# Eight-core decoder block: own and neighbour norms placed earlier, first chunk loaded in halves, gate stores ahead of the pair request, branch products started in other banks

**Profiler page.** How to read it: one execution, slowest core, us unless ns; L and a number is a source line. 1 busy time by engine, 2 the same in 40 slices (tenths; PEclk the granted TensorE clock), 3 DMA queues, 4 the chain that set the end, 5 groups by cost and what they waited for, 6 DMA issues and landing times.

```text
span 730.9 us, 12614 instructions; the slowest of 8 cores (709.3 to 730.9 us)
## 1 busy us (share of the span) xinstructions
PE 663.6 (91%) x5092; PEld 634.2 (87%) x5092; DVE 441.2 (60%) x776; ACT 393.1 (54%) x742; POOL 54.2 (7%) x19
## 2 busy tenths in 40 slices
PE   7997998999999958957799999999799998989995
PEld 7967998999999958957698899899699998979995
DVE  4685957877567546265358764455243266877764
ACT  5857356776877654231346555535245486444453
POOL 1000000000000000520205443000000000000000
PEclk9998999999999978987999999978687887899998
DMA  8899856689859989962374645885975443586741
GB/s 243 281 281 274 265 156 159 172 220 258 206 174 273 202 276 274 257 176 65 94 237 134 208 149 152 240 244 123 277 221 156 161 130 116 189 253 252 257 159 57
DMA packets 123029, 146.64 MB, mean 201 GB/s; under 512 B 35351, under 2 KB 107963, under 8 KB 113244
## 3 DMA queue, kind: packets, MB, share of 16 engines
q1 hardware_dynamic: 122972, 145.85, 68.4%
HBM read 115.10 MB, written 30.73 MB: 200 GB/s over the span
## 4 chain that ended last, share of the span: by engine, by line
PE 37%; DVE 23%; ACT 14%; DMA 10%; issue 8%; SPq 6%; POOLq 1%; POOL 1%; DVEq 0%; ACTq 0%
PE bank L1905 10%; PE bank L1906 10%; PE bank L1907 10%; ACT rgh L857 4%; DMA w_raw<-w_all 3%; DVE tmp L1315 2%; DVE v_t L1658 2%; DMA toep<-toep_d 2%; DVE t L1663 2%; ACT sm L964 2%; PE bank L2127 1%; DMA g_in<-gains 1%; ACT L964 1%; SPq L625 1%; DVE ev L1386 1%
## 5 line engine op out<-in xcount | busy, mean ns | idle before, releaser
L1345 DVE TENSOR_TENSOR rgl<-w_raw,rgh 128x2048 fp32r<-128x2048 f32 (+1 forms) x36 | 80.9, 2247 | 92.7 <-ACT rgh L857 92.6
L1905 PE MATMUL bank<-hoh,rgh 128*128 128x256 f32 x416 | 130.7, 314 | 0.0
L1906 PE MATMUL bank<-hol,rgh 128*128 128x256 f32 x416 | 125.3, 301 | 0.0
L1907 PE MATMUL bank<-hoh,rgl 128*128 128x256 f32 x416 | 125.3, 301 | 0.0
L1905 PE MATMUL bank<-h1h,w1h 128*128 128x256 f32 x384 | 111.3, 290 | 5.8 <-DVE w1l L1330 3.9
L857 ACT ACTIVATE rgh<-w_raw 128x2048 fp32r<-128x2048 f32 (+1 forms) x47 | 88.4, 1880 | 41.0 <-PE bank L1907 31.3
L1906 PE MATMUL bank<-h1l,w1h 128*128 128x256 f32 x384 | 109.2, 284 | 0.0
L1907 PE MATMUL bank<-h1h,w1l 128*128 128x256 f32 x384 | 109.1, 284 | 0.0
L1905 PEld LDWEIGHTS bank<-hoh,rgh 128*128 128x128 f32 x416 | 89.6, 215 | 2.8 <-issue 2.4
L1906 PEld LDWEIGHTS bank<-hol,rgh 128*128 128x128 f32 x416 | 89.3, 215 | 1.9 <-issue 1.5
L1907 PEld LDWEIGHTS bank<-hoh,rgl 128*128 128x128 f32 x416 | 89.0, 214 | 0.0
(11 more groups left out here) (360 smaller groups left out, 1554.5 us busy)
## 6 DMA issues: line engine op xcount, KB each, us to landing
w_raw<-w_all SPq DMA_DIRECT2D x50, 1024.0 KB, 6.7
xb<-x_all SPq DMA_DIRECT2D x13, 1024.0 KB, 7.7
xt<-x_tok SPq DMA_DIRECT2D x12, 1024.0 KB, 8.5
u_d<-ev SPq DMA_DIRECT2D x16, 384.0 KB, 8.6
v_u<-u_d SPq DMA_DIRECT2D x48, 128.0 KB
q_d<-stage SPq DMA_DIRECT2D x8, 512.0 KB, 4.7
qraw<-q_d SPq DMA_DIRECT2D x7, 512.0 KB, 9.1
ca_d<-ca SPq DMA_DIRECT2D x8, 384.0 KB, 6.6
```

Source lines behind the costliest of these rows:

```text
L1345: nc.vector.tensor_tensor(lo, w_raw[:, i % 2, :, 0:kt, :], hi.bitcast(F32), ALU.subtract).then_inc(w_lo, 1)
L1905: nc.tensor.matmul(out, ah, bh, start=(start and n == 0), stop=False)
L1906: nc.tensor.matmul(out, ah, bl, start=False, stop=False)
L1907: mm = nc.tensor.matmul(out, al, bh, start=False, stop=(stop and n == len(pairs) - 1))
```

**Old kernel.**

- median of 3 runs: 730.23 us (728.11 to 740.49)
- profiled execution: 732.7 us
- span of its slowest core (core 1): 730.9 us
- spans of the 8 cores: 709.3 to 730.9 us
- busy on core 1: PE 663.6 (91%), PEld 634.2 (87%), DVE 441.2 (60%), ACT 393.1 (54%), POOL 54.2 (7%)
- DMA: 68.4% of 16 engines' time, 201 GB/s
- chain that ended last, by engine: PE 37%, DVE 23%, ACT 14%, DMA 10%, issue 8%, SP queue 6%

**Reference program.**

```
h = rms_norm(x, norm_g);  proj = h @ w_in
u, z_ssm, q, k, v, z_attn, q_mem, z_mem, gate_logits = split(proj)
y  = gelu(s5_ssm(u, ...));  y = y * sigmoid(y @ w_glu + b_glu);  o_ssm = y * silu(z_ssm)
o_attn = dilated_window_attention(q, k, v, rel_bias, ...) * silu(z_attn)   # 3 groups, mixed by lse
o_mem  = softmax(q_mem . k_mem) v_mem * silu(z_mem)     # k_mem, v_mem from rms_norm(mem)
g = sigmoid(gate_logits + b_gate)
merged = g0 * (o_ssm @ w_br_ssm) + g1 * (o_attn @ w_br_attn) + g2 * (o_mem @ w_br_mem)
return rms_norm(x + merged @ w_out, final_norm_g)
```

**Change tried.** Five pieces that don't depend on each other:

1. **First chunk in halves.** The first tokens and the first weight pair are loaded, split and multiplied in two halves of the contraction.
2. **Chunk 0.** The three evictions of the position bias (`brow`) and the products ahead of them leave the `qt` loop for the slots behind it, the store of `bias_d` with them. `split` 1 moves behind the `qt` loop, and the pieces of the `v` weights (`P_V`) into its steps 1 to 4.
3. **Norms.** In `job_slots` the own job starts one chunk earlier (`sq` 8 at the end of chunk 6) and every step of jobs 8 and 9 stands one slot earlier; in `JOB_BEATS` jobs 10 and 11 stand up to one beat earlier. The loads of tokens and pairs in the last chunk follow.
4. **State chunks.** `v_w` gets a semaphore of its own, for which DVE waits instead of PE.
5. **End.** `store_gates` stands ahead of `load_pair` on SP. The first branch beat takes banks 3 to 5 instead of 0 to 2, the second 0 to 2, and so on.

```diff
-        own = {1: ("sq",), 2: ("root",), 3: ("recip",), 4: ("spread",), 5: ("keep", "scale"), 6: ("split",)}
-        prev = {4: ("sq",), 5: ("root",), 6: ("recip",), 7: ("spread", "keep")}
...
+            if chunk == NCORES - 2 and slot == 7:
+                steps.append(("sq", NCORES))
...
+        own = {0: ("root",), 1: ("recip",), 2: ("spread",), 3: ("keep",), 4: ("scale",), 5: ("split",)}
+        prev = {3: ("sq",), 4: ("root",), 5: ("recip",), 6: ("spread",), 7: ("keep",)}
...
-    JOB_BEATS = {0: [("scale", 9), ("sq", 10), ("split", 9)], 1: [("root", 10)],
-                 2: [("recip", 10), ("spread", 10)], 3: [("keep", 10), ("scale", 10), ("split", 10), ("sq", 11)],
-                 4: [("root", 11)], 5: [("recip", 11), ("spread", 11), ("keep", 11)],
-                 6: [("scale", 11), ("split", 11)]}
+    JOB_BEATS = {0: [("scale", 9), ("sq", 10), ("root", 10), ("split", 9)], 1: [("recip", 10), ("spread", 10)],
+                 2: [("keep", 10), ("scale", 10), ("split", 10)], 3: [("sq", 11), ("root", 11)],
+                 4: [("recip", 11), ("spread", 11), ("keep", 11)], 6: [("scale", 11), ("split", 11)]}
...
# SP
-            load_x(0)
-            load_pair(0)
-            sp.dma_start(g_in[:, :, :], gains).then_inc(g_loaded, 16)
+            for half in range(2):
+                ks = slice(KD // 2 * half, KD // 2 * (half + 1))
+                sp.dma_start(xb[0][:, ks, :], x_all[0][:, ks, :]).then_inc(x_loaded[0] if half else x_half, 16)
+                sp.dma_start(w_raw[:, 0, :, ks, :], w_all[0][:, :, ks, :]).then_inc(w_loaded[0] if half else w_half, 16)
+                if half == 0:
+                    sp.dma_start(g_in[:, :, :], gains).then_inc(g_loaded, 16)
...
-                if k == 2:
-                    sp.wait_ge(brow_neg, 3)
-                    sp.dma_start(bias_d.rearrange("g h x -> h g x"), brow[:, :, :]).then_inc(bias_kept, 16)
...
+                if s == N_P1:
+                    sp.wait_ge(brow_neg, 3)
+                    sp.dma_start(bias_d.rearrange("g h x -> h g x"), brow[:, :, :]).then_inc(bias_kept, 16)
...
-                             rot_d[gs, :, 0:2, :].rearrange("g p a c -> p g (a c)")).then_inc(done, 16)
+                             rot_d[gs, :, 0:2, :].rearrange("g p a c -> p g (a c)")).then_inc(vw_loaded[i], 16)
...
+                if b and BEATS[b - 1][0] == "gate":
+                    store_gates(BEATS[b - 1][1])
                 if b + N_STAY + 3 < NPAIR:
                     load_pair(b + N_STAY + 3)
...
# ACT, the qt loop
-                if k == 0:
-                    job_step("split", 1)
-                if k == 2:
+                if k == 1:
                     act.wait_ge(w_loaded[P_V % 2], 16 * (P_V // 2 + 1))
...
+            job_step("split", 1)
             job_step("sq", 1)
...
# DVE
-            for g in range(3):
-                dve.wait_ge(brow_mm, g + 1)
-                nc.vector.tensor_scalar(brow[:, g, :], psum[5 + g][0:NH, 0:384], -1.0, None,
-                                        ALU.mult).then_inc(brow_neg, 1)
...
+                if s_at == N_P1 - 1:
+                    for g in range(3):
+                        dve.wait_ge(brow_mm, g + 1)
...
             def weigh_chunks(v):
 
+                dve.wait_ge(vw_loaded[v % 2], 16 * (v // 2 + 1))
...
# PE
-                pe.wait_ge(v_loaded[i], 96 * (v // 2 + 1))
+                pe.wait_ge(v_loaded[i], 80 * (v // 2 + 1))
...
                 if n == 0:
+                    pe.wait_ge(sb_kept, 12)
+                    pe.wait_ge(ma_exp, 2 * MH)
+                if n == 1:
                     pe.wait_ge(m_ev, u)
-                    pe.wait_ge(sb_kept, 12)
...
-                    out = psum[3 * (n % 2) + e][:, 0:OWN]
+                    out = psum[3 - 3 * (n % 2) + e][:, 0:OWN]
                     if n == 0:
                         pe.wait_ge(o_split, e + 1)
```

More of the change, by code:

```diff
@@ L372, in build_program @@
     v_loaded = [sem(f"v_loaded{i}") for i in range(2)]
+    vw_loaded = [sem(f"vw_loaded{i}") for i in range(2)]
     v_mm, v_kept, v_red = sem("v_mm"), sem("v_kept"), sem("v_red")
@@ L802, in _ @@
                     load_y()
-                if b and BEATS[b - 1][0] == "gate":
-                    store_gates(BEATS[b - 1][1])
                 if b == B_BR - 2:
@@ L850, in high @@
                 if i < N_STAY and i != P_KT:
-                    if i == 0:
-                        act.wait_ge(g_loaded, 16)
                     for k in range(KD):
@@ L999, in _ @@
             nc.scalar.activation(small_m[:, 0, 0:1], eps[:, 0:1], ACT.Copy)
-            job_step("split", 0)
-            high(0)
+            H = KD // 2
+            act.wait_ge(x_half, 16)
+            nc.scalar.activation(h1h[0][:, 0:H, :], xb[0][:, 0:H, :], ACT.Copy).then_inc(x_half_hi, 1)
+            act.wait_ge(w_half, 16)
+            act.wait_ge(g_loaded, 16)
+            for k in range(H):
+                high_piece(0, k)
+            act.wait_ge(x_loaded[0], 16)
+            nc.scalar.activation(h1h[0][:, H:, :], xb[0][:, H:, :], ACT.Copy).then_inc(x_hi, 1)
+            act.wait_ge(w_loaded[0], 16)
+            for k in range(H, KD):
+                high_piece(0, k)
             high(1)
@@ L1569, in table_slot @@
                     response(u)
-            job_step("split", 0)
+            H = KD // 2
+            dve.wait_ge(x_half_hi, 1)
+            nc.vector.tensor_tensor(h1l[0][:, 0:H, :], xb[0][:, 0:H, :], h1h[0][:, 0:H, :].bitcast(F32),
+                                    ALU.subtract).then_inc(x_half_lo, 1)
             dve.wait_ge(g_loaded, 16)
-            low(0)
+            for k in range(H):
+                low_piece(0, k)
+            dve.wait_ge(x_hi, 1)
+            nc.vector.tensor_tensor(h1l[0][:, H:, :], xb[0][:, H:, :], h1h[0][:, H:, :].bitcast(F32),
+                                    ALU.subtract).then_inc(h_ready, 1)
+            for k in range(H, KD):
+                low_piece(0, k)
             low(1)
@@ L1597, in _ @@
                     first_scores_low(k - 1)
-                if k == 1:
-                    job_step("split", 1)
-                if k >= 2:
-                    for e in range(4 * (k - 2) // 3, 4 * (k - 1) // 3):
-                        low_piece(P_V, e)
+                if 1 <= k <= KD // 2:
+                    for e in range(2):
+                        low_piece(P_V, 2 * (k - 1) + e)
             first_scores_low(KD - 1)
+            job_step("split", 1)
             for c, i in SLOTS:
@@ L1956, in piecewise @@
                 for k in range(KD):
+                    if pair == 0 and first and k == KD // 2:
+                        pe.wait_ge(h_ready, 1)
                     if first and k < KD - 1:
@@ L1968, in one_pass @@
                 if kind == "u" and i == 0:
-                    pe.wait_ge(h_ready, c + 1)
+                    if c:
+                        pe.wait_ge(h_ready, c + 1)
+                    else:
+                        pe.wait_ge(x_half_lo, 1)
                 if kind == "q" and i == 0:
@@ L2010, in _ @@
                     job_step("spread", 0)
-                if PASSES[p] == ("q", 0, 1):
+            for c, i in SLOTS:
+                one_pass(pass_at(c, i))
+                for what, j in job_slots(c, i):
+                    job_step(what, j)
+                if N_P1 * c + i == KS:
                     pe.wait_ge(bias_in, 32)
@@ L2019, in _ @@
                                          stop=True).then_inc(brow_mm, 1)
-            for c, i in SLOTS:
-                one_pass(pass_at(c, i))
-                for what, j in job_slots(c, i):
-                    job_step(what, j)
                 if N_P1 * c + i == S_TAB:
```

31 lines of the change are left out of this document (18 added, 13 removed).

**Outcome.** The edit saved 1.0% of the run time.

The changed kernel takes 722.12 us (median of 4 runs, 719.30 to 722.83; the kernel before 730.06). The ratio is 0.9896, with a 95% interval of 0.986 to 0.993: some 1% faster, and 2% is not reached. The forecast was 722.8 us. The number agrees, but several terms that make it up do not.

The account below looks back on a forecast made before the run. PE, busy 91%, was taken as a stream of products with holes. 732.7 - 0 - 0 + 1.4 - 7.6 - 0.6 - 0.6 = 725.3 us, less 2.5: 722.8 us, range 717 to 727 us.

Parts of the forecast that it names:

- First chunk in halves: Kernel start: PE starts at most 3.87 us sooner but then waits for loads; 0 us gained.
- Chunk 0: Wait of 4.38 us before the first `v` pass: a sooner pass gives its lead to a DVE-bound stretch; 0 us.
- Last chunk: Transpose `spread` 9 runs sooner but holds the last pass; `mirrored` goes out later, a loss of 1.4 us.
- I let them land then again: Last chunk: assumes job 9's tokens land at 258.24 again, as SP issues them behind chunk 6's stores in both orders.
- slower than before: Rival: SP held at `m_d`, `toep_d` stores crowded, `mirrored` issued later than 283; 731.8 us, chance 0.13.
- Job 10 a beat earlier: PE's hole of 11.31 us for `hpl` at 332.67 closes as the chain moves 12.67 us earlier; gain 7.6 us.
- `hpl` to 332.52 - 12.67 = 319.85: Job 10's term: `hpl` ends 12.67 us sooner with its whole chain, before PE is ready at 321.36.
- a new hole of over 6 us between 310 and 330: Sign, to be read in the changed profile, that would show the prediction wrong.
- State chunks: Wait of 4.38 us at 364.17: `v_m` is issued one place earlier in the queue; gain 0.6 us.
- End: First branch beat starts at once, its third product still waits for the low half (1.92 us at 653.94); gain 0.6 us.
- The median: Profiled run lies 2.5 us above the median of 730.23; the same is taken off the sum, giving 722.8 us.
- the hole moves: Rival: PE stops in beat 2 for chunk 0's weighing and evictions, job 10 gains only 3 us; 727.4 us, chance 0.20.

Follow-up runs that it names:

- chunk0_back: The changed kernel with the bias evictions and `split` 1 back in the query loop; 721.23 us, ratio 0.990.
- beats_only: The kernel before with the new `JOB_BEATS` and nothing else; 729.32 us, ratio 0.993.
- store_only: The kernel before with the gate stores ahead of the pair request in SP's queue, banks unchanged; 726.98 us, ratio 0.996.
- slots_back: The changed kernel with the last chunk's slots and loads as in the kernel before, the new beats kept; 717.98 us, ratio 0.985.

**Why the prediction was right, and where its steps were not.**

The forecast of 722.8 us met 722.1, but the working only in part, and that the sum came within 1 us is partly luck: a term too large and one too small stand in it. By its own steps:

- **First chunk in halves, 0 us.** Right: 0.3 +- 1.2 us. PE did start at 9.2, and the query pass came at 34.43 on core 1 with the same wait of 1.00 us.
- **Chunk 0, 0 us.** Near: the edit costs at most some 1 us (0.9 +- 0.8). That a sooner `v` pass gives its lead away is what `chunk0_back` showed; the reason given, that DVE sets the pace there, was not tried.
- **Last chunk, a loss of 1.4 us.** Right in sign and size: 1.6 +- 1.0. The path was not quite the one forecast, as one assumption in it failed. "I let them land then again" (258.24): the tokens were issued 4 us later on core 1 and landed at 262.9, so the hole was 12.10 us, and phase 2, forecast level, started some 2 to 4 us later on the mean of the cores. The stores of `toep_d` did take 4.63 us in the quieter queue, as forecast (4.70). `mirrored` went out at 283.03, which is the point that the rival *slower than before* named; it cost less than that rival had it, since PE was late too and waited 3.05 us.
- **Job 10 a beat earlier, a gain of 7.6 us.** Too large: 4.8 +- 1.7 by `beats_only`. The step that failed is "`hpl` to 332.52 - 12.67 = 319.85". The first half of the shift was right: `scale` 10 took 6.90 us beside GpSimd and ended 3.07 us after it. But the chain was moved as a piece, and GpSimd's next low half was not: it now lay beside `hpl`, which took 6.39 instead of 2.28 us. The chain was also late as a whole, `scale` at 310.64 and not at about 306, as the bias turn came 5 us later. The bias table behind it, named as the next late thing, thus made PE wait 6.72 us, from 323.7 to 330.4: by the prediction's own sign, a new hole of over 6 us between 310 and 330, this step is wrong.
- **State chunks, 0.6 us.** The wait fell by that on core 1, the time did not: undone, the kernel is no slower (1.2 +- 0.9 us quicker on the mean span).
- **End, 0.6 us.** Too small, and the wrong term. I took the gain from PE's wait at the third branch product. What the store order removed was ACT's wait for the gate stores, 13.8 us in four on core 1 and all gone, and `store_only` gains 1.8 +- 0.9. The banks, which I credited with the first product, gain nothing alone, and the store order by itself brings that product's wait to 0.61 us on every core.
- **The median.** I took off 2.5 us, by which the profiled execution lay above the median; the lower clock of its cores 0 and 1 may be a part of that. Of the rivals, *the hole moves* came nearest in kind, with another releaser.

So the term for job 10 was some 3 us too large, that for the end 1 us too small. The parts measured one by one make -4.8 - 1.8 + 1.6 + 0.9 + 1.2 - 0.3 = -3.2 us (the banks not counted: 1.3 more alone, not tried undone). Measured is -6.3 +- 0.8. The missing 3 us lie about at the edge of what these intervals add up to (2.9 as the root of their squares), and the parts may be worth more together; which it is stays open. The terms were run on different chips, but the kernel before was run beside each group, and its mean spans (717.7, 717.7 and 717.3 us) differ by 0.4 at most.

**What to carry to other kernels.**

When a chain is moved, move its neighbours in the trace too: list what each *other* engine does at the new place of every instruction of the chain, and not only at the first. An instruction that waits for a DMA gained nothing here by standing earlier on its engine: put what is ready ahead of it, and no pass behind its result. Nor did closing a hole pay by itself: whether it does, a run with the edit undone shows at once.

**What the runs showed of the hardware.**

The two cores of a pair (0 and 1, 2 and 3, and so on) do not share the time evenly: over the 42 runs of before the quicker of a pair took 711 and the slower 724 us on the mean, and which one is slower changes from run to run. In `slots_back` the query pass starts at 30.6 on core 0 and 33.0 on core 1, at 35.4 on core 2 and 31.1 on core 3, so the difference is there by the first query pass. The metric, the slowest of eight, is set by four such pairs; why one of a pair is ahead was not tried. And GpSimd's 4.6 us for a low half are not free help, since VectorE operations with two inputs in SBUF stand still beside them (`hpl` 6.39 instead of 2.28 us): with two fewer of them the kernel is 4.7 +- 2.3 us faster, and 4.4 +- 1.0 on top of `slots_back`.
